# DeltaNet recurrence: two engines take the new values, and the state is decayed in an instruction of its own

## What was changed

VectorE now copies the first two pairs of the new values, ScalarE the last two, each with a semaphore of its own, so that TensorE waits for both (before `u`, `write` and `inner`). VectorE then multiplies the whole state by the chunk's decay into a new tile, before `write` has run. After `write` it adds the product, in one instruction of 512 columns that reads two PSUM banks, where four instructions of 128 columns had multiplied and added.

```diff
--- before.py
+++ after.py
@@ -1302,12 +1302,16 @@
     state, v_new = ph.sb("state", [P, PAIRS, DV]), ph.sb("v_new", [P, PAIRS, DV])
     o, o_sq = ph.sb("o", [P, N_WANTED, PAIRS, DV]), ph.sb("o_sq", [P, PAIRS, DV])
     ss, std, rstd = (ph.sb(n, [P, N_WANTED, PAIRS]) for n in ("ss", "std", "rstd"))
-    ps_v, ps_kv, ps_w, ps_own = ([ph.ps(f"{n}{i}", [P, HALF]) for i in range(2)] for n in ("v", "kv", "w", "own"))
+    decayed = ph.sb("decayed", [P, PAIRS, DV])
+    ps_v, ps_w, ps_own = ([ph.ps(f"{n}{i}", [P, HALF]) for i in range(2)] for n in ("v", "w", "own"))
+    kv_pair = ph.ps("kv", [P, 2, HALF])
+    ps_kv = [kv_pair[:, c] for c in range(2)]
     ps_m, ps_o = ps_w[0], ps_own[1]
     ld_w = ph.sem("ld_w")
     zeroed, state_zeroed, own_mm, own_done = (ph.sem(n) for n in ("zeroed", "state_zeroed", "own_mm", "own_done"))
     m_filled, m_free = ph.sem("m_filled"), ph.sem("m_free")
-    v_full, vn_done, kv_done, s_done = (ph.sem(n) for n in ("v_full", "vn_done", "kv_done", "s_done"))
+    v_full, vn_done, vn_act, kv_done, d_done, s_done = (
+        ph.sem(n) for n in ("v_full", "vn_done", "vn_act", "kv_done", "d_done", "s_done"))
     o_done, o_copied, osq_done, sum_done, std_done, rstd_done, on_done = (
         ph.sem(n) for n in ("o_done", "o_copied", "osq_done", "sum_done", "std_done", "rstd_done", "on_done"))
     block = ph.stack.enter_context(nc.Block())
@@ -1370,6 +1374,10 @@
                 dst, func = {"sbq": (g.sbq, ACT.Copy), "z": (g.z, ACT.Silu), "gate": (g.gates, ACT.Sigmoid)}[what]
                 to = O_ORDER.index(no) if what == "z" else no
                 act.activation(dst[:, to], own_bank(i)[:, 0:W], func).then_inc(own_done, 1)
+            elif kind == "read":
+                n, = index
+                act.wait_ge(v_full, 2 * n + 2)
+                act.activation(v_new[:, 2:4], ps_v[1][:, 0:2 * DV].rearrange("p (b v) -> p b v", b=2), ACT.Copy).then_inc(vn_act, 1)
             elif kind == "w":
                 n, = index
                 act.wait_ge(m_filled, m_no["w", n] + 1)
@@ -1409,17 +1417,19 @@
         for kind, *index in ORDER:
             if kind == "read":
                 n, = index
-                for r in range(2):
-                    dve.wait_ge(v_full, 2 * n + r + 1)
-                    dve.tensor_copy(v_new[:, 2 * r:2 * r + 2], ps_v[r][:, 0:2 * DV].rearrange("p (b v) -> p b v", b=2)).then_inc(vn_done, 1)
+                dve.wait_ge(v_full, 2 * n + 1)
+                dve.tensor_copy(v_new[:, 0:2], ps_v[0][:, 0:2 * DV].rearrange("p (b v) -> p b v", b=2)).then_inc(vn_done, 1)
+                if n + 1 < CHUNKS:
+                    if n:
+                        dve.wait_ge(s_done, n)
+                    by = g.chunk_decay[:, n % 2, n // 2].unsqueeze(2).to_broadcast([P, PAIRS, DV])
+                    dve.tensor_tensor(decayed[:], state[:], by, ALU.mult).then_inc(d_done, 1)
             elif kind == "write":
                 n, = index
                 dve.wait_ge(kv_done, n + 1)
-                for b in range(PAIRS):
-                    c, e = divmod(b, 2)
-                    ins = dve.scalar_tensor_tensor(state[:, b], state[:, b], g.chunk_decay[:, n % 2, n // 2, b:b + 1],
-                                                   ps_kv[c][:, e * DV:(e + 1) * DV], ALU.mult, ALU.add)
-                ins.then_inc(s_done, 1)
+                dve.wait_ge(d_done, n + 1)
+                dve.tensor_tensor(state[:].rearrange("p (c e) v -> p c (e v)", c=2), decayed[:].rearrange("p (c e) v -> p c (e v)", c=2),
+                                  kv_pair[:, :, 0:2 * DV], ALU.add).then_inc(s_done, 1)
             elif kind == "std":
                 i = index[0] - WANTED
                 dve.wait_ge(osq_done, i + 1)
@@ -1478,7 +1488,8 @@
                 n, = index
                 s = n % T_SLOTS
                 if n:
-                    pe.wait_ge(vn_done, 2 * n)
+                    pe.wait_ge(vn_done, n)
+                    pe.wait_ge(vn_act, n)
                 for e, r, c in quarters:
                     pe.matmul(ps_v[r][halves[c], e * DV:(e + 1) * DV], inv[halves[r], 2 * c + e, n], value[halves[r], s, 2 * c + e],
                               start=e == 0, stop=False, skip_group_check=True)
@@ -1508,14 +1519,16 @@
                                   skip_group_check=True)
             elif kind == "write":
                 n, = index
-                pe.wait_ge(vn_done, 2 * n + 2)
+                pe.wait_ge(vn_done, n + 1)
+                pe.wait_ge(vn_act, n + 1)
                 for e, r, c in quarters:
                     mm = pe.matmul(ps_kv[c][halves[r], e * DV:(e + 1) * DV], k_rest[halves[c], n % T_SLOTS, 2 * r + e],
                                    v_new[halves[c], 2 * r + e], start=True, stop=True)
                 mm.then_inc(kv_done, 1)
             elif kind == "inner":
                 n, = index
-                pe.wait_ge(vn_done, 2 * n + 2)
+                pe.wait_ge(vn_done, n + 1)
+                pe.wait_ge(vn_act, n + 1)
                 for b in range(PAIRS):
                     for r, half in enumerate(halves):
                         mm = pe.matmul(ps_o[half, b * DV:(b + 1) * DV], intra[:, n - WANTED, PAIRS * r + b], v_new[:, 2 * r + b % 2],
```

## The computation

```python
def step(state, inp):                      # one chunk of 64 tokens, every head
    q_i, k_i, u_i, w_i, g_i, a_i = inp
    v_new = u_i - jnp.einsum("bhck,bhkv->bhcv", w_i, state)
    o = (jnp.einsum("bhck,bhkv->bhcv", q_i * jnp.exp(g_i)[..., None], state)
         + jnp.einsum("bhij,bhjv->bhiv", a_i, v_new))
    g_last = g_i[..., -1:]
    k_dec = k_i * jnp.exp(g_last - g_i)[..., None]
    state = state * jnp.exp(g_last)[..., None] + jnp.einsum("bhck,bhcv->bhkv", k_dec, v_new)
    return state, o
_, o = lax.scan(step, state0, xs)          # 16 chunks, 8 heads, keys 64 wide, values 128 wide
```

## The kernel as it stood

| | us |
|---|---|
| time, median of 3 runs (lowest to highest) | 783.4 (782.41 to 784.47) |
| the profiled execution: its time | 783.92 |
| its span on the slowest core | 782.6 |
| the fastest core's span | 767.0 |
| TensorE busy, of that span | 667.7 (85%) |
| VectorE busy | 382.8 (49%) |
| ScalarE busy | 254.0 (32%) |
| the recurrence's 16 chunks, about | 428 to 517 |
| busy from 430 to 500 (70 us): TensorE / VectorE / ScalarE | 67.6 / 25.5 / 17.2 |

### One profiled run, no edit

The page is one execution under the profiler, slowest core; times in us unless marked ns, Lnnn a source line. Parts: engine busy times, 40 slices in busy tenths (PEclk is TensorE's granted clock), DMA queues, the critical chain, the costliest instruction groups (busy, mean ns, idle before and its releaser), DMA issues. The chain is left out here.

```text
span 782.6 us, 13514 instructions; the slowest of 8 cores (767.0 to 782.6 us)
## 1 busy us (share of the span) xinstructions
PE 667.7 (85%) x5570; PEld 560.0 (72%) x5575; DVE 382.8 (49%) x627; ACT 254.0 (32%) x462; POOL 108.1 (14%) x81
## 2 busy tenths in 40 slices
PE   0627898988899679898998999888999969999994
PEld 0416687967667567776887888773468969999994
DVE  3799757537635799950000334324554465444201
ACT  5235323355453244433211122543342012333101
POOL 0021212443121412111211000002331000000000
PEclk9857999889899979999999999996599998999998
DMA  8993576112848736665612988826202699888400
GB/s 262 287 333 133 160 223 209 55 45 84 227 103 226 243 108 198 178 178 188 269 41 97 321 284 264 317 108 238 84 1 62 232 326 346 298 279 273 159 2 27
DMA packets 74783, 146.19 MB, mean 187 GB/s; under 512 B 20897, under 2 KB 40545, under 8 KB 74594
## 3 DMA queue, kind: packets, MB, share of 16 engines
q1 hardware_dynamic: 74722, 145.33, 57.3%
HBM read 123.74 MB, written 21.04 MB: 185 GB/s over the span
## 5 line engine op out<-in xcount | busy, mean ns | idle before, releaser
L1074 PE MATMUL prep_ps_s<-h_hi,h_w_hi 128*128 128x512 f32 x256 | 109.3, 427 | 19.8 <-ACT prep_stage L764 16.7
L1074 PE MATMUL prep_ps_s<-h_lo,h_w_hi 128*128 128x512 f32 x256 | 104.0, 406 | 0.0
L1074 PE MATMUL prep_ps_s<-h_hi,h_w_lo 128*128 128x512 f32 x256 | 103.9, 406 | 0.0
L1074 PEld LDWEIGHTS prep_ps_s<-h_hi,h_w_hi 128*128 128x128 f32 x256 | 50.1, 196 | 36.8 <-issue 15.9
L1939 PE MATMUL tail_ps_b<-tail_h,weights_ring 128*128 128x130 f32 x544 | 62.5, 278 | 0.0
L1939 PEld LDWEIGHTS tail_ps_b<-tail_h,weights_ring 128*128 128x128 f32 x544 | 62.5, 194 | 0.0
L1074 PEld LDWEIGHTS prep_ps_s<-h_hi,h_w_lo 128*128 128x128 f32 x256 | 49.8, 195 | 12.2
L1074 PEld LDWEIGHTS prep_ps_s<-h_lo,h_w_hi 128*128 128x128 f32 x256 | 50.0, 195 | 10.6
L865 POOL TENSOR_TENSOR h_w_lo<-h_raw,h_w_hi 128x1024 fp32r<-128x1024 f32 x15 | 35.7, 2383 | 154.1 <-ACT h_w_hi L745 154.1
L1902 DVE SCALAR_TENSOR_TENSOR tail_u<-tail_ps_b,tail_taps,tail_u 128x128 f32<-128x128 f32 x88 | 30.9, 351 | 41.8 <-ACT tail_u L1846 40.2
L274 DVE SCALAR_TENSOR_TENSOR pa_acc<-table,c_act,pa_acc 128x1024 f32<-128x1024 f32 x35 | 46.8, 1337 | 3.9 <-DMA table<-w_ada_dram 1.6
(11 more groups left out here) (265 smaller groups left out, 1154.3 us busy)
## 6 DMA issues: line engine op xcount, KB each, us to landing
weights_ring<-w_tail_dram SPq DMA_DIRECT2D x79, 512.0 KB, 9.5
table<-w_ada_dram SPq DMA_DIRECT2D x48, 512.0 KB, 13.1
early<-w_tail_dram SPq DMA_DIRECT2D x29, 512.0 KB, 9.2
h_raw<-w_in_dram SPq DMA_DIRECT2D x25, 514.0 KB, 6.2
proj_dram<-prep_stage SPq DMA_DIRECT2D x32, 256.0 KB, 3.7
tables_dram<-table SPq DMA_DIRECT2D x32, 256.0 KB, 4.5
table<-tables_dram SPq DMA_DIRECT2D x16, 512.0 KB, 8.3
table<-proj_dram SPq DMA_DIRECT2D x12, 512.0 KB, 5.7
```

What stands on the lines that cost most here:

```text
L1074: mm = pe.matmul(ps[half][:], w, h, start=q == 0 and i == 0, stop=q == KD - 1 and i == 2)
```

## Expected

The prediction took TensorE to set the pace in the recurrence. From 783.4 us it took off 0 for the VectorE and ScalarE gains and added 0.6 for 33 waits: 784.0 us, range 781.2 to 786.8.

## Timing with the edit

Slower: a run takes 0.84% more time than it did.

The changed kernel takes 789.5 us (median of 4 runs, 789.01 to 791.88) where the kernel before takes 783.4 us. The ratio is 1.0084, with a 95% interval of 1.006 to 1.0108: slower by 6.1 us. The spans of the eight cores in the profiled execution were 772.2 to 790.6 us, in their mean 779.5; before they were 767.0 to 782.6, in their mean 774.9.

The account below looks back on a forecast made before the run.

Parts of the forecast that it names:

- TensorE sets the pace, and the gains of VectorE and ScalarE only widen slack: Recurrence: copies had 0.69 us of slack, the state update 0.27 us, so both gains take 0 us off the path.
- The add takes no more than 0.76 us, a ScalarE copy about 0.39 us: Recurrence: 512-column add at most 0.76 us, 0.36 us less than four updates; ScalarE needs about 0.39 us for 256 columns.
- 33 added waits, 0.02 us each, 0.6 us in all: TensorE in the recurrence: 15 waits at u, 15 at write, 3 at inner, already met when reached, adding 0.6 us.
- the pause of 0.17 us in weight loading: Gap ahead of an own block, where TensorE's sequencer passes two waits after u; taken as nearest price, mostly hidden under matmuls.
- The way to slower: TensorE: each of 33 added waits costs the full 0.17 us, 5.6 us, giving 789 us; slower by over 0.3% had chance 0.20.
- the 2.5 us behind ScalarE: TensorE's waits over the recurrence: 2.5 us behind ScalarE's own_gates appears, while VectorE does not appear.

## Looking back

### Why the prediction was wrong

**The main cause.** The change adds 33 wait instructions to TensorE's program, because the new values come from two engines with a semaphore each. With them in the chunks the refills of TensorE's instructions come later, in a stage whose DMA engines are at full share for most of the time: TensorE stands idle at the ends of 256-instruction blocks for 4.1 us a core where it was 2.1 (gaps over 0.3 us that no wait explains; they return every 256 records, with one packet of 16,384 bytes on the instruction queue ahead of the end of each). With both engines counting on one semaphore, and all else of the change kept, the kernel ran at 0.9994 of the time before. The kernel before with nothing but 33 redundant waits at those places ran at 1.0079, and the change at 1.0084. So the waits are shown to cause the loss; the late refills are the part of it that the traces show, 2.0 of the 4.6 us by which the mean span of the cores grew.

**"TensorE sets the pace, and the gains of VectorE and ScalarE only widen slack": right.** A short chunk keeps its 1.09 us from own block to `write` and its 2.12 us from `write` to `read`, although the update now takes 0.69 us instead of 1.12. Without the added waits the division of work gave 0.9994 (0.9962 to 1.0027), neither gain nor loss beyond that interval.

**"The add takes no more than 0.76 us, a ScalarE copy about 0.39 us": right.** They took 0.69 and 0.39 us.

**"33 added waits, 0.02 us each, 0.6 us in all": this step failed.** It took the pause of 0.17 us in weight loading, ahead of the own block that follows `u`, for the price of two waits, and most of it as hidden. The trace before speaks against that reading. Only every other own block has waits in the program. The one at 477.42, behind `u`, has none, and the pause is there; the one at 479.57, which does not follow `u`, has two, one of them an instruction of 51 ns recorded at 478.8, and the view shows no pause. The records of these waits from 474 to 480 (how many, then the shortest, the median and the longest in ns), and the two blocks:

```profile
L1460 PEldq EVENT_SEMAPHORE  x2: 51/51/51, 474.5 to 478.8; - x2
...
477.42 0.97 PEld L1462 LDWEIGHTS recur_ps_own<-h_own,weights_ring 128*128 128x128 f32 x8 [0.17 <-issue]
...
479.57 0.97 PEld L1462 LDWEIGHTS recur_ps_own<-h_own,weights_ring 128*128 128x128 f32 x8
...
```

In the chunks without a block end the waits cost in fact nothing: these last 4.28 or about 5.17 us (medians) in every kernel. The price is at the block ends. There, with the loads as they were, the kernels with 33 waits in their chunks have 4.1 to 5.0 us of gaps a core, against 0.9 to 2.5 us in those with none, and their ratios are 1.006 to 1.0084. So 33 waits cost 4.7 to 6.6 us (these ratios of 783.4 us) and not 0.6.

**The way to slower was named for another reason.** It gave 789 us, from the full 0.17 us for each of the 33 waits. The time agrees with the measured 789.5 us by luck, as the mechanism does not: at a fixed price for each wait, 32 such instructions at the start of the recurrence would have cost nearly the same, and they gave 0.9983. And the range, to 786.8 us, left out this time, because the price was taken from the wrong row. The trace before held a better one: TensorE's waits had a line of 2.4 us released by "issue", three gaps with up to 1.3 us in one piece, beside the 2.5 us behind ScalarE that the prediction quoted.

**What the runs settle, and what stays open.** Shown are that the added instructions cause the loss (taken away, it goes; put into the kernel before, it comes); that it does not matter whether they are met when reached (33 waits for counts reached a chunk earlier: 1.006); that 10 or 32 of them ahead of the chunks do not make it (1.0019 and 0.9983), nor 4 the gap of the third chunk; and that the gaps go where the DMA engines are not full: with the burst of loads cut from nine blocks to four, the DMA share in the sixth chunk fell from about 1.0 to 0.72 and 0.42, and its gap from 1.06 us to none, with the same TensorE program. In the chunks whose share stayed about 1.0 the gaps stayed, and so did the difference between the two kernels, 2.1 us a core with the smaller burst and 2.0 with the larger. Open is why so few instructions, 4 ahead of the third chunk's gap, delay a refill by so much: its packet started 5.3 us after TensorE began the preceding block, where before it was 4.2 us, and 3.8 to 4.4 us in the three kernels with waits only at the start. Their number alone is small, 33 in some 3000 records of that stage. That the pattern of waits moves the requests against the bursts of table and weight loads fits, but was not tried apart. The recurrence also grew by only 3.2 of the 4.6 us by which the mean span did. The two stages ahead of it grew by 1.0 and 1.6 us and the attention shrank by 1.0 us, in one execution each and without a change of their code. This may be more than chance: the recurrence begins at 415.8 to 416.5 us in the four kernels with 15 or 33 waits in their chunks and the larger burst, and at 413.2 to 414.7 us in the five with none, though at 415.0 and 414.9 us in the pair with the smaller burst. No run explains it.

### What to carry to other kernels

Where one engine is full and the others have slack, count what a change adds to the full engine's instruction stream before counting what it takes off the others. Two producers of one tile can count on a single semaphore, so that the consumer waits once and the wait needs no instruction of its own; here this gave back the whole loss, 0.9994 in place of 1.0084. Idle time released by "issue" in the middle of a group is a bound like any other: look whether it returns every 256 instructions and what the DMA engines do there.

### What the hardware showed that was not expected

TensorE's instruction refills compete with data. A refill is one packet of 16,384 bytes, which took 0.9 to 2.0 us in the recurrence before and 0.9 to 2.8 us after the change. On the core with the longest span it started 5.7 us after TensorE began the preceding block in the third chunk, and TensorE went on 2.4 to 3.0 us after the packet's start. A block of 256 instructions is about 7.1 us of work here. In the two kernels together, none of the 67 block ends of the recurrence whose packet started within 4.5 us of the block's beginning has a gap over 0.3 us, and 30 of the 32 whose packet started after 5.5 us have one. In the sixth chunk of the changed kernel with the smaller burst they started 2.0 to 2.9 us after the block began, where in the changed kernel it was 5.3 to 6.3 us, and no gap came. In the kernel before the gaps in the recurrence are 2.1 us a core and in the stage ahead of it another 3.8 us, and cutting the first burst of loads from nine blocks to four, which changes nothing that is computed, took the kernel before to 0.9958 (0.9921 to 0.9995) of its time.
